# Two-layer hybrid backbone step: weight products in native float32 from sixteen landing slots, instead of three float32r products of split operands

## The chip, the cores and the metric

The kernel runs on one core of one Trainium2 chip. Its engines are TensorE (PE: matrix products, with a weight-load stream of its own, PEld), VectorE (DVE), ScalarE (ACT), GpSimd (POOL) and SyncE (SP, which here only issues DMAs). The metric is the device time of one execution in microseconds, lower is better. It is the median of several runs.

## The reference, cut to what matters

Two streams share the weights: 128 context tokens and 256 latent tokens, 384 rows in three tiles of 128. There are two layers. For each of them the reference computes

```
h  = RMSNorm(x) * (1 + scale1) + shift1            # modulation rows from silu(c) @ w_mod
z  = h @ w_in                                      # 1024 -> 7680 columns
y_a = gMLP gating, y_b = differential attention (8 heads), y_c = real 2-D DFT
merged = sum_b sigmoid(g_b) * (y_b @ w_br_b)
x += gate1 * (merged @ w_out)
h2 = RMSNorm(x) * (1 + scale2) + shift2
a = silu(h2 @ w_g[e]) * (h2 @ w_u[e]);  y += gates[:, e] * (a @ w_d[e])   # 16 experts, each token uses 2
x += gate2 * y
```

Inputs, weights and outputs are float32. The weight products are those with w_in, w_br_a, w_br_b, w_br_c, w_out, w_e_gate, w_e_up and w_e_down. The expert products work on at most 128 gathered rows per expert (a second pass for fuller experts stands in the program behind a flag).

## The kernel before, in words

**The stream of weights.** SP loads all weights into a ring of RAW = 6 slots `raw`, 512 KB each. One slot is a "pair": two blocks of 128 rows by 512 columns. The table CHUNKS (`lay_stream`) fixes the order: for each layer 84 dense pairs (36 for w_in without the gates, 24 for its gate columns, 16 for w_br_a, w_br_c and w_br_b, 8 for w_out), then modulation chunks, then 192 expert pairs (12 an expert: 4 gate, 4 up, 4 down). SP waits before each load until the slot's former content is released.

**The split.** A product in float32r (a 4-byte type that TensorE takes in a faster, less exact mode) is not exact enough here, so each operand is written as high + low part. ACT copies a landed pair to `wh` (dense) or `wxh` (experts), which rounds it to float32r. The low part is raw minus high: POOL computes `wl` for dense pairs (L1949), DVE computes `wxl` for expert pairs (L2466). Activations are split the same way: `hTh`/`hTl`, and the halves of `yaT`, `ycT`, `ybT`, `mT`, `xeT`, `eaT` and `oes`; ACT writes the high half and DVE the low half. `mm3` (L606) then issues three matrix products into the same PSUM bank: high·high, high·low, low·high. Rings of 3 dense and 6 expert pairs hold the parts.

**Dense part.** For each pair PE multiplies 2 blocks with 3 token tiles: six products of 128x128 by 128x512. `dense()` is a generator; the rest of the layer is written by hand around `pump(n)`, which issues n pairs between the small steps (DFT, gating, the eight attention heads), so that PE has work while ACT and DVE handle softmax and norms. Those steps themselves already use native float32: L886 and L896 (DFT), L952 (scores), L980 (values), L639 (modulation).

**Experts.** For each expert PE turns the 128 gathered rows (8 transposes, L615), multiplies with 8 gate/up pairs, turns the activation (4 transposes) and multiplies with 4 down pairs: 24 products an expert. The result rows are scattered to memory, except those of the last two experts, which stay in `oes` (high and low) and are put back to token order by PE at L1316 (6 sums of four float32r products at each layer's end). After a layer PE runs 30 filler products (`spin`, L620) while DVE closes the residual.

**Order of the work.** It is written out by hand, one program per engine; semaphores tie them. Nothing is scheduled by costs. The expert loop has its experts 4 to 11 in a hardware loop.

Of the kernel before, what the change touches and what calls it, by code (L numbers as in the profile page):

```python
# [12 lines left out]
P = 128  # L25
# [13 lines left out]
RAW = 6  # L39
FILL_ROUTER = (4, 4, 4, 6, 16)  # L40
RING = 3
RING_MOE = 6
# [21 lines left out]
POOL_Q = ()  # L64
# [21 lines left out]
def lay_stream():  # L86

    chunks, low, counts, dense, moe = [], [], {}, [], []
# [4 lines left out]
    def add_pairs(names):  # L93
        for name in names:
            chunks.append(("pair", len(low)))
            counts[name] = counts.get(name, 0) + 1
            low.append((name, counts[name]))

    for l in range(DEPTH):
        for i, n in enumerate(FIRST_ORDER if l == 0 else ()):  # L100
            for half in range(2):
                if not in_own_buffer(0, n, half):
                    add_mod(0, n, half)
            if i == 1:
                add_pairs(["lo_pool"] * FIRST_PAIRS)
        dense.append((len(low) if l else 0, len(chunks)))
        for d in range(PAIRS_DENSE - (FIRST_PAIRS if l == 0 else 0)):
            add_pairs(["lo_pool"])
# [4 lines left out]
        moe.append((len(low), len(chunks)))  # L113
        for q in range(0, PAIRS_EXPERT * NE, 2):
            add_pairs(["lo_pool" if i % PAIRS_EXPERT in POOL_Q else "lo_dve" for i in (q, q + 1)])
    return chunks, low, dense, moe


CHUNKS, LOW, _DENSE, _MOE = lay_stream()
# [22 lines left out]
assert PAIRS_EXPERT % RING_MOE == 0 and PAIRS_EXPERT % RAW == 0 and PAIRS_DENSE % 2 == 0  # L142
# [10 lines left out]
def bank_of(u):  # L153
# [18 lines left out]
AUX_ROUNDS = R_NORM2  # L172
ROW = D + 2 * NE
CLEAR_AT = 20
LOOSE = NE - 2
# [9 lines left out]
    full_even=KD // 2, full_odd=KD // 2, hT_hi=KD, hT_ready=KD,  # L185
    tile_turned=2 * NT, tile_front=NT, tile_back=NT, tok_acc=1, back_acc=2 * NT, row_copied=2 * NT,
    aux_ready=AUX_ROUNDS, aux_free=AUX_ROUNDS,
    in_evac=N_IN, gate_evac=3 * 6, br_evac=3 * 6, out_evac=2,
    v_sumsq=1, v_meansq=1, v_root=1, vn_done=1, ya_tok=1, ya_hi=4, ya_ready=4,
    yc_hi=4, yc_ready=4, dft_copied=4,  # L190
# [5 lines left out]
    yb_hi=HEADS, yb_ready=HEADS, merged_done=6, mT_hi=KD, mT_ready=KD, x_mid=NT,  # L196
    logit_acc=1, logit_copied=1, score_done=1, mask_done=1, slot_acc=1, slot_done=2, flag_ready=1,
    h2_copied=NT, h2_out=16 * (NT + 1), gate_ready=1,
    pick_ready=PICKED, idx_acc=PICKED, idx_ready=PICKED, table=16 * (2 * NT + 2), pickT_ready=2, scattered0=16 * LOOSE // 2, scattered1=16 * LOOSE // 2, zeroed=16 * 6, parts_in2=16 * 2, parts_added=NT, X_acc=NE + 1, xe_hi=NE + 1, xe_ready=NE + 1,
    gathered0=16 * NE // 2 + 32, gathered1=16 * NE // 2 + 32, silu_done=NE,  # L200
    a_done=NE, eT_acc=NE, eT_hi=NE, eT_ready=NE, out_hi=NE + 1, out_ready=3,
# [2577 lines left out]
```

## Time and profile before

| what | value |
|---|---|
| median of 3 runs | 1650.97 us (1650.15 to 1654.37) |
| span of the profiled execution | 1646.0 us |
| PE busy | 1567.6 us, 95% of the span |
| DVE / ACT / POOL busy | 1047.2 / 923.8 / 530.5 us |
| mean granted TensorE clock | 0.984 |
| DMA moved | 381.77 MB, mean 232 GB/s |

The page gives the profiled execution by its span alone, 1646.0 us from the first to the last instruction; the median of the runs is 5.0 us above it. The two expert stages lie at about 523 to 825 us and 1335 to 1625 us; the rest is the start and the dense stages. The 40 slices of the page show PE at 8 or 9 tenths nearly everywhere, the DMA engines at 9 tenths in the start and the expert stages and at 3 to 6 in the dense ones.

A matrix product's duration in the trace includes its way through the array, so the durations of two following products overlap. What one costs is read from the distance between two starts.

### The profile page before, as it was taken

What the parts mean: (1) busy time and instruction counts of PE and PEld (TensorE: products, weight loads), DVE (VectorE), ACT (ScalarE), POOL (GpSimd) and SP (SyncE); (2) the same over time, 40 slices, a digit from 0 to 9 for tenths busy, and PEclk for the clock granted to TensorE, in tenths of its full rate; (3) what the DMA queues carried; (4) which work ended last, traced back from release to release, by engine and by line L of the source; (5) the groups of instructions that cost most, each with busy time, mean ns of one, the idle gap of its engine ahead of it and who ended that gap; (6) DMA issues with size and microseconds to landing.
All of it is one profiled execution on the core that took longest, in us unless ns stands there. A gap on an engine that the chain in (4) does not pass through costs nothing.

```text
span 1646.0 us, 21287 instructions
## 1 busy us (share of the span) xinstructions
PE 1567.6 (95%) x7693; PEld 1234.8 (75%) x7693; DVE 1047.2 (64%) x1385; ACT 923.8 (56%) x1284; POOL 530.5 (32%) x271
## 2 busy tenths in 40 slices
PE   7999999989999999999889999999999989999996
PEld 4677778877775887888676777787767778888885
DVE  2226546673355898998862357377433479899998
ACT  3343445434335788888644343444353458888893
POOL 2344554444532111111234445444445131111112
PEclk9999999999998999999999999999999999999998
DMA  9765343344359999999946543422443469999995
GB/s 363 265 199 167 115 128 91 102 130 143 115 174 334 344 385 362 370 377 364 368 170 210 187 154 112 133 90 89 144 147 111 157 224 379 378 368 378 381 368 205
DMA packets 153822, 381.77 MB, mean 232 GB/s; under 512 B 21060, under 2 KB 26886, under 8 KB 153724
## 3 DMA queue, kind: packets, MB, share of 16 engines
q1 hardware_dynamic: 122704, 325.32, 56.2%
q10 hardware_dynamic: 20140, 36.56, 6.3%
q0 software_dynamic: 10880, 18.59, 3.1%
q8 instruction: 60, 0.98, 0.2%
q14 instruction: 38, 0.31, 0.1%
HBM read 378.55 MB, written 27.93 MB: 247 GB/s over the span
## 4 chain that ended last, share of the span: by engine, by line
PE 70%; DVE 12%; DMA 10%; ACT 5%; issue 2%; ACTq 0%; SPq 0%; POOL 0%; DVEq 0%; POOLq 0%
PE ps L606 56%; PE ps L615 4%; DVE wxl L2466 4%; DMA raw<-w_e_down 4%; DMA raw<-w_e_up 3%; PE ps L639 2%; PE ps L952 2%; ACT wxh L1826 1%; DMA own<-w_mod 1%; PE ps L980 1%; PE ps L886 1%; DVE uv L2241 1%; ACT wh L1331 1%; PE ps L658 1%; PE ps L650 1%
## 5 line engine op out<-in xcount | busy, mean ns | idle before, releaser
L1949 POOL TENSOR_TENSOR wl<-raw,wh 128x1024 fp32r<-128x1024 f32 x168 | 409.8, 2443 | 531.7 <-ACT wh L1331 531.5
L2466 DVE TENSOR_TENSOR wxl<-raw,wxh 128x1024 fp32r<-128x1024 f32 x384 | 454.5, 1220 | 55.2 <-ACT wxh L1826 52.5
L1826 ACT ACTIVATE wxh<-raw 128x1024 fp32r<-128x1024 f32 x384 | 402.6, 1061 | 92.4 <-DMA raw<-w_e_down 35.4
L606 PE MATMUL ps<-wxh,xeT 128*128 128x512 f32 x1024 | 341.3, 399 | 4.0 <-issue 2.5
L1331 ACT ACTIVATE wh<-raw 128x1024 fp32r<-128x1024 f32 x168 | 176.7, 1056 | 227.6 <-PE ps L606 223.2
L606 PE MATMUL ps<-wh,hTh 128*128 128x512 f32 x720 | 293.2, 407 | 5.9 <-DVE hTl L2088 3.3
L606 PE MATMUL ps<-wh,hTl 128*128 128x512 f32 x720 | 281.9, 392 | 0.0
L606 PE MATMUL ps<-wl,hTh 128*128 128x512 f32 x720 | 281.5, 391 | 0.0
L606 PEld LDWEIGHTS ps<-wxh,xeT 128*128 128x128 f32 x1024 | 193.3, 189 | 46.8 <-issue 4.3
L606 PE MATMUL ps<-wxl,xeT 128*128 128x512 f32 x512 | 199.9, 390 | 0.0
L606 PEld LDWEIGHTS ps<-wh,hTh 128*128 128x128 f32 x720 | 135.7, 188 | 40.7 <-issue 7.9
L606 PEld LDWEIGHTS ps<-wh,hTl 128*128 128x128 f32 x720 | 135.6, 188 | 29.6
L606 PEld LDWEIGHTS ps<-wl,hTh 128*128 128x128 f32 x720 | 135.8, 189 | 27.5 <-issue 0.5
L606 PE MATMUL ps<-wxh,eaT 128*128 128x512 f32 x480 | 153.2, 390 | 0.0
L606 PEld LDWEIGHTS ps<-wxl,xeT 128*128 128x128 f32 x512 | 96.9, 189 | 18.5 <-issue 0.5
L606 PEld LDWEIGHTS ps<-wxh,eaT 128*128 128x128 f32 x480 | 90.1, 188 | 18.7
L606 PE MATMUL ps<-wxl,eaT 128*128 128x512 f32 x240 | 93.4, 389 | 0.0
L1984 POOL DMA_INDIRECT part_rows<-oe_row_odd,slot_table x12 | 13.0, 1085 | 188.6 <-ACT oe_row_odd L1853 188.6
L606 PE MATMUL ps<-wh,mT 128*128 128x512 f32 x192 | 61.4, 397 | 0.0
L606 PE MATMUL ps<-wh,ybT 128*128 128x512 f32 x192 | 61.1, 393 | 0.0
L1671 ACT ACTIVATE aT<-ps 128x512 f32<-128x512 f32 (+1 forms) x32 | 17.4, 545 | 75.3 <-PE ps L615 75.3
L1984 POOL DMA_INDIRECT part_rows<-oe_row_even,slot_table x10 | 10.9, 1094 | 144.7 <-ACT oe_row_even L1853 144.7
(282 smaller groups left out, 2177.3 us busy)
## 6 DMA issues: line engine op xcount, KB each, us to landing
raw<-w_e_gate SPq DMA_DIRECT2D x128, 512.0 KB, 6.5
raw<-w_e_up SPq DMA_DIRECT2D x128, 512.0 KB, 5.8
raw<-w_e_down SPq DMA_DIRECT2D x128, 512.0 KB, 5.5
raw<-w_in SPq DMA_DIRECT2D x120, 512.0 KB, 3.7
own<-w_mod ACTq DMA_DIRECT2D x27, 1024.0 KB, 7.6
raw<-w_mod SPq DMA_DIRECT2D x36, 512.0 KB, 5.1
raw<-w_br_b SPq DMA_DIRECT2D x16, 512.0 KB, 3.8
raw<-w_out SPq DMA_DIRECT2D x16, 512.0 KB, 3.8
```

The lines of the kernel that those rows point to most:

```text
L606: ins = pe.matmul(out, act_hl[i], w_hl[j], start=start and n == 0, stop=stop and n == 2)
L615: return pe.transpose(out, in_, ident[0:n, 0:n])
L639: last = pe.matmul(ps[32 * j:32 * j + 32, bank, :], cs[:, 4 * half + j, :], w[:, j, :], start=half == 0, stop=half == 1 and not (n in GATE ...
L650: last = pe.matmul(ps[:, bank, at0 + 2 * k:at0 + 2 * k + 2], modrow[:, slot, k * P:(k + 1) * P], sel2[:, :], start=True, stop=True)
L658: pe.matmul(ps[:, bank, :], selb[:, g, :], modrow[:, slot, :], start=True, stop=True).then_inc(sem("gate_acc"), 1)
L952: last = pe.matmul(out, qT[rows, t * P:(t + 1) * P], keys, start=True, stop=True)
L1331: act.activation(wh[:, p % RING, :, :], raw[:, c % RAW, :, :], ACT.Copy).then_inc(sem("hi_done"), 1)
L1671: act.activation(aT[:, 4 * i:4 * i + n, :], ps[:, 3, 0:n * P].rearrange("p (k n) -> p k n", k=n), ACT.Copy).then_inc(sem("aT_copied"), 1)
L1826: act.activation(wxh[:, q % RING_MOE, :, :], raw[:, place, :, :], ACT.Copy).then_inc(sem("hi_done"), 1)
L1949: pool.tensor_tensor(wl[:, p % RING, :, :], raw[:, PAIR_CHUNK[p] % RAW, :, :], wh[:, p % RING, :, :].bitcast(F32), ALU.subtract).then_inc( ...
L1984: pool.indirect_dma_start(part_rows[:, :], bass.IndirectOffsetOnAxis(ap=index, axis=0), oe_rows[k % 2][:, :], None, bounds_check=last_part ...
L2466: dve.tensor_tensor(wxl[:, q % RING_MOE, :, :], raw[:, expert_chunk(l, 0, q)[0], :, :], wxh[:, q % RING_MOE, :, :].bitcast(F32), ALU.subtr ...
```

## The change

Every weight product becomes one native float32 `matmul` whose moving operand is the landed slot itself. The split parts and their rings go, and with them all the operations on ACT, DVE and POOL that made them. An activation is now written once: even blocks by DVE, odd blocks by ACT for the norm, `ybT` and `mT`; DVE alone for `ycT` and `yaT`; ACT alone for `xeT`, `eaT` and `oes`. A slot is released when PE has used it (`pair_used`), and PE waits for the landing itself. The room goes to 16 landing slots. The small loads of layer 0 stay behind the sixth pair; in layer 1 they stand behind the sixteenth. The expert loop is written out for all 16 experts. The product that puts the last two experts' rows back is native too. The number of filler products is unchanged.

```
-RAW = 6
+RAW = 16
-        def mm3(out, act_hl, w_hl, start, stop):
-            for n, (i, j) in enumerate(T3):
-                ins = pe.matmul(out, act_hl[i], w_hl[j], start=start and n == 0, stop=stop and n == 2)
-            return ins
         def wait_pair(p):
-            pe.wait_ge(sem(LOW[p][0]), LOW[p][1])
+            c = PAIR_CHUNK[p]
+            pe.wait_ge(landed[c % RAW], landed_at(c))
+        def pair(p):
+            return raw[:, PAIR_CHUNK[p] % RAW, :, :]
...
-                                last = mm3(ps[:, base + t, :], (hl[0][:, c], hl[1][:, c]),
-                                           (wh[:, p % RING, i, :], wl[:, p % RING, i, :]),
-                                           start=k == 0, stop=k == 2 * pairs - 1)
+                                last = pe.matmul(ps[:, base + t, :], act[:, c], pair(p)[:, i, :],
+                                                 start=k == 0, stop=k == 2 * pairs - 1)
...
-                for odd in range(2):
-                    for s in range(2):
-                        last = pe.matmul(ps[:, LAST_BANKS[u], :], pickT[:, odd, t, :], oes[odd][:, s, half * W:(half + 1) * W],
-                                         start=odd == 0 and s == 0, stop=odd == 1 and s == 1)
+                for odd in range(2):
+                    last = pe.matmul(ps[:, LAST_BANKS[u], :], pickT[:, odd, t, :], oes[odd][:, half * W:(half + 1) * W],
+                                     start=odd == 0, stop=odd == 1)
...
-                pool.tensor_tensor(wl[:, p % RING, :, :], raw[:, PAIR_CHUNK[p] % RAW, :, :],
-                                   wh[:, p % RING, :, :].bitcast(F32), ALU.subtract).then_inc(sem("lo_pool"), 1)
...
-                dve.tensor_tensor(wxl[:, q % RING_MOE, :, :], raw[:, expert_chunk(l, 0, q)[0], :, :],
-                                  wxh[:, q % RING_MOE, :, :].bitcast(F32), ALU.subtract).then_inc(sem("lo_dve"), 1)
```

On PE, the first dense products of layer 0, before the change (L615 turns the normed rows, L606 is `mm3`):

```order
23 L615 MATMUL ps<-ident,xn 128x128 x3
24 L606 MATMUL ps<-wh,hTh 128x512
25 L606 MATMUL ps<-wl,hTh 128x512
26 L606 MATMUL ps<-wh,hTl 128x512
27 L606 MATMUL ps<-wh,hTh 128x512
28 L606 MATMUL ps<-wl,hTh 128x512
29 L606 MATMUL ps<-wh,hTl 128x512
```

The same place after the change, and ahead of it the DFT product of the kernel before, which is native already:

```order
289 L886 MATMUL ps<-dft_lat,f_in 128x512 x2
```

```order
15 L571 MATMUL ps<-ident,xn 128x128 x3
16 L754 MATMUL ps<-raw,hTn 128x512 x3
22 L571 MATMUL ps<-ident,xn 128x128 x3
23 L754 MATMUL ps<-raw,hTn 128x512 x3
24 L606 MATMUL ps<-sel_133,modrow 128x2 x4
25 L571 MATMUL ps<-ident,xn 128x128 x3
```

Nine instructions a block become three. The DFT step is two instructions in the program at each of its eight places.

On DVE, the end of layer 0's expert stage before the change (`ae` is the gated activation, `wxl` a weight's low part, `pickT` the matrix that puts rows back):

```order
524 L2507 TENSOR_TENSOR ae<-ps,sg 128x512
525 L2466 TENSOR_TENSOR wxl<-raw,wxh 128x1024
526 L2484 CAST slot_token<-slot_table 128x1
527 L2485 TENSOR_SCALAR pickT<-iota,slot_token 128x384
528 L2466 TENSOR_TENSOR wxl<-raw,wxh 128x1024 x2
529 L2512 TENSOR_TENSOR eaT_last<-ps,eaT_last 128x512
530 L2518 SCALAR_TENSOR_TENSOR oe_even<-ps,slot_gate,oe_even 128x1024
531 L2484 CAST slot_token<-slot_table 128x1
532 L2485 TENSOR_SCALAR pickT<-iota,slot_token 128x384
533 L2596 TENSOR_TENSOR y<-y,gbc 128x1024
```

and after it:

```order
368 L2300 TENSOR_TENSOR ae<-ps,sg 128x512 x2
369 L2279 CAST slot_token<-slot_table 128x1
370 L2280 TENSOR_SCALAR pickT<-iota,slot_token 128x384
371 L2279 CAST slot_token<-slot_table 128x1
372 L2280 TENSOR_SCALAR pickT<-iota,slot_token 128x384
373 L2349 TENSOR_TENSOR y<-y,gbc 128x1024
```

The low parts of the last activation and of `oe_even` no longer stand between the last gated activation and the residual on DVE.

## Rows read from the trace of the kernel before

**Rows 1.** Page, busy time, share of the span, instructions:
```profile
PE 1567.6 (95%) x7693; PEld 1234.8 (75%) x7693; DVE 1047.2 (64%) x1385; ACT 923.8 (56%) x1284; POOL 530.5 (32%) x271
```

**Rows 2.** Stages: length, busy (instructions) of each engine, clock, DMA share, GB/s:
```profile
core 0: us, PE busy (x) PEld busy (x) DVE busy (x) ACT busy (x) POOL busy (x), PEclk, DMA share, GB/s
668.00:805.00 137.00, 137.00 (x645) 113.83 (x644) 125.92 (x123) 117.48 (x124) 17.88 (x16) 1.00 0.98 370
805.00:845.00 40.00, 28.71 (x136) 23.27 (x134) 31.24 (x42) 12.96 (x21) 9.98 (x8) 0.87 0.53 196
523.30:825.00 301.70, 291.92 (x1346) 239.09 (x1344) 269.30 (x269) 242.27 (x259) 54.55 (x42) 0.99 0.98 367
1335.00:1624.50 289.50, 288.03 (x1339) 237.33 (x1339) 266.93 (x265) 239.91 (x254) 52.03 (x41) 0.99 0.97 366
```

**Rows 3.** Groups of PE products of a low part: busy us, mean ns, idle:
```profile
L606 PE MATMUL ps<-wl,hTh 128*128 128x512 f32 x720 | 281.5, 391 | 0.0
...
L606 PE MATMUL ps<-wxl,xeT 128*128 128x512 f32 x512 | 199.9, 390 | 0.0
```

**Rows 4.** Timeline of PE, start us, duration us, in both kinds of stage:
```profile
301.65 0.39 PE L606 MATMUL ps<-wh,hTh 128*128 128x512 f32 x1
...
302.33 0.39 PE L606 MATMUL ps<-wh,hTh 128*128 128x512 f32 x1
...
599.91 0.62 PE L606 MATMUL ps<-wxh,xeT 128*128 128x512 f32 x2
...
600.59 0.62 PE L606 MATMUL ps<-wxh,xeT 128*128 128x512 f32 x2
```

**Rows 5.** Timeline, a native product, PE and its weight loads:
```profile
112.00 1.98 PE L886 MATMUL ps<-dft_lat,f_in 128*128 128x512 f32 x4 [0.49 <-ACT mcol L1368]
...
112.54 0.19 PEld L886 LDWEIGHTS ps<-dft_lat,f_in 128*128 128x128 f32 x1 [0.24 <-issue]
112.97 0.19 PEld L886 LDWEIGHTS ps<-dft_lat,f_in 128*128 128x128 f32 x1 [0.24 <-issue]
```

**Rows 6.** All instructions of line L886: duration min/median/max, first and last start:
```profile
L886 PE MATMUL ps<-dft_lat,f_in x32: 590/592/697, 112.0 to 960.7; 128*128 128x512 f32 x32
```

**Rows 7.** Page, costliest groups, splits of the weights: busy us, mean ns, idle:
```profile
L1949 POOL TENSOR_TENSOR wl<-raw,wh 128x1024 fp32r<-128x1024 f32 x168 | 409.8, 2443 | 531.7 <-ACT wh L1331 531.5
L2466 DVE TENSOR_TENSOR wxl<-raw,wxh 128x1024 fp32r<-128x1024 f32 x384 | 454.5, 1220 | 55.2 <-ACT wxh L1826 52.5
L1826 ACT ACTIVATE wxh<-raw 128x1024 fp32r<-128x1024 f32 x384 | 402.6, 1061 | 92.4 <-DMA raw<-w_e_down 35.4
```

**Rows 8.** Waits of PE in total us, times, longest us:
```profile
PE ps L1316 <- DVE oe_odd L2662: 9.1, 2, 4.9
PE ps L615 <- DVE mT L2352: 6.4, 6, 1.5
...
PE ps L606 <- DVE eaT_last L2512: 5.8, 2, 4.7
PE ps L615 <- DVE e_odd L2307: 5.0, 2, 2.5
...
PE ps L914 <- DVE uv L2252: 2.4, 2, 1.2
```

**Rows 9.** Timeline, all engines, end of layer 0's expert stage:
```profile
811.38 0.39 PE L606 MATMUL ps<-wxh,eaT 128*128 128x512 f32 x1
...
816.45 0.80 PE L606 MATMUL ps<-wxh,eaT_last 128*128 128x512 f32 x1 [4.68 <-DVE eaT_last L2512]
...
829.23 0.80 PE L1316 MATMUL ps<-oe_even,pickT 128*128 128x512 f32 x2 [4.15 <-DVE oe_odd L2662]
...
836.28 6.86 PE L620 MATMUL ps<-ident 128*128 128x128 f32 x60
...
841.18 0.69 DVE L2676 TENSOR_TENSOR x<-x,y 128x512 f32<-128x512 f32 x1
...
844.50 0.33 PE L615 MATMUL ps<-ident,xn 128*128 128x128 f32 x1 [0.95 <-DVE xn L2081]
```

More of the change, by code:

```diff
@@ L63 @@
 PAIRS_EXPERT = 12
-POOL_Q = ()
 HEAD = 8
@@ L86, in lay_stream, with add_pairs @@
 def lay_stream():
-    chunks, low, counts, dense, moe = [], [], {}, [], []
+    chunks, dense, moe = [], [], []
+    pairs = [0]
     def add_mod(l, n, half):
         chunks.extend([("mod", (l, n, half))] * 2)
[L93 to L97, printed above, removed]
+    def add_pairs(n):
+        for _ in range(n):
+            chunks.append(("pair", pairs[0]))
+            pairs[0] += 1
     for l in range(DEPTH):
@@ L104, in lay_stream @@
             if i == 1:
[L105 to L108, printed above, removed]
+                add_pairs(FIRST_PAIRS)
+        dense.append((pairs[0] if l else 0, len(chunks)))
+        add_pairs(PAIRS_DENSE - (FIRST_PAIRS if l == 0 else 0))
         for b in beside_router(l):
@@ L112, in lay_stream @@
                     add_mod(*b, half)
[L113 to L119, printed above, removed]
+        moe.append((pairs[0], len(chunks)))
+        add_pairs(PAIRS_EXPERT * NE)
+    return chunks, dense, moe
+CHUNKS, _DENSE, _MOE = lay_stream()
 DENSE0, DENSE_CHUNK0 = [p for p, _ in _DENSE], [c for _, c in _DENSE]
@@ L412, in second_pass, with every_expert @@
         eng.end_ifs()
-    def expert_loop(eng, expert):
-        for e in range(4):
-            expert(e, e)
-        with eng.Fori(0, (NE - 8) // 4) as i:
-            for k in range(4):
-                expert(i * 4 + (4 + k), k)
-        for e in range(NE - 4, NE):
+    def every_expert(expert):
+        for e in range(NE):
             expert(e, e % 4)
     def is_expert(e, n):
-        return isinstance(e, int) and e == n
+        return e == n
     landed = [sem(f"chunk_landed{i}") for i in range(RAW)]
@@ L560, in load_down @@
                     src = w_ed[bass.ds((l * NE + e) * W + i * P, P), :].rearrange("p (k n) -> p k n", k=2)
-                sp.dma_start(raw[:, place, :, :], src).then_inc(landed[place], 16)
+                slot_free(c)
+                sp.dma_start(raw[:, c % RAW, :, :], src).then_inc(landed[c % RAW], 16)
             for i in range(HEAD):
-                if i < RAW:
-                    for name, value in released(MOE_CHUNK0[l] + i - RAW).items():
-                        sp.wait_ge(sem(name), value)
-                else:
-                    split(l, 0, i - RAW)
                 load_up(0, i, i)
@@ L1265, in tensor_program @@
             head()
-            expert_loop(pe, expert)
+            every_expert(expert)
             def turn(e, b):
@@ L1636, in scalar_program @@
                           qk[:, :, 1, 0, :]).then_inc(sem("kv_out"), 16)
-            assert done[0] == DENSE0[l] + PAIRS_W_IN + RING
-            def beside(n):
-                for _ in range(n):
-                    hi(done[0])
-                    done[0] += 1
             def copy_q(h):
@@ L2099, in norm_cols @@
                         first_columns(1)
                     for g, c in ((0, slice(0, P)), (1, slice(P, T))):
-                        ins = dve.tensor_scalar(full[:, 0, c], aux(r)[:, c], scl[:, which, k, g:g + 1],
-                                                shf[:, which, k, g:g + 1], ALU.mult, ALU.add)
-                    ins.then_inc(sem("full_even"), 1)
-                    if k and not halfway:
-                        low(k - 1)
-                    low(k)
-                low(KD - 1)
```

574 lines of the change are left out of this document (188 added, 386 removed).

## The prediction, made before the changed kernel was run

> **What bounds the kernel now.** I read the page's busy times first. PE is busy 1567.6 of 1646.0 us, DVE 1047.2, ACT 923.8, POOL 530.5 [rows 1]. So PE is idle for 78.4 us in all, and no other engine comes near. The one thing that could deceive is the expert stage, where the DMA engines are at 0.98 as well and DVE is busy 126 of 137 us. The table by stages answers it: between 668 and 805 us PE is busy 137.00 of 137.00 us at full clock [rows 2]. PE sets the pace there too, with DMA and DVE close behind. I then asked the timeline what one weight product costs PE. The same block's high product starts again after 302.33 - 301.65 = 0.68 us in the dense stage and 600.59 - 599.91 = 0.68 us in the expert stage [rows 4]. That is three float32r products at 0.227 us each. Their durations of 0.39 us overlap and say nothing of the price. Both stages have the same step, so neither waits for data inside a run of products.
>
> The splits are off this path. POOL, DVE and ACT spend 409.8, 454.5 and 402.6 us on the weights' parts [rows 7], and at the price of 0.68 us a product PE hardly ever waits for them. The table of PE's waits [rows 8] names small things at the seams: 9.1 us for the low part of `oe_odd`, 6.4 for `mT`, 5.8 for `eaT_last`, 5.0 for the softmax result, 2.4 for the gMLP input.
>
> **The products.** A layer has 84 dense pairs of six products and 192 expert pairs of two, 504 + 384 = 888, both layers 1776. The trace bears this out: each product has exactly one record with a weight's low part, 720 with `hTh` (60 of the 84 pairs) and 512 with `xeT` (128 of the 192) [rows 3].
>
> A native product of the same shape, 128x128 by 128x512, is there in the DFT step. The program holds two such instructions at each of eight places, and the trace has 32 records, not 16 [rows 6]. A native product is thus two records. Their weight loads start 112.97 - 112.54 = 0.43 us apart, and four records take 1.98 us, of which the longest alone is 0.70: (1.98 - 0.70) / 3 = 0.427 a record [rows 5, 6]. The step from the first product to the second, which has another weight, lies among these four and costs nothing extra. So a product will cost 2 x 0.4275 = 0.855 us in place of 0.68, that is 0.175 more: 1776 x 0.175 = +310.8 us. Fewer instructions, but more time in the array.
>
> Rows that put the last experts' results back (L1316): 24 places where two float32r products (2 x 0.227 = 0.454) become one native of 0.855: 24 x 0.401 = +9.6 us.
>
> **What is removed elsewhere.** The split work on ACT, DVE and POOL, 1267 us of busy time in rows 7 alone, is worth nothing by itself: it lies beside PE's products, which get longer. Its worth is only in the idle time of PE:
> - End of layer 0's experts [rows 9]. Before, 811.8 us (the last ordinary product) to 843.1 us (the end of the fillers) are 31.3 us, with waits of 4.7 and 4.2 and products at half clock after the first (the stage's mean clock is 0.87 [rows 2]). Now DVE no longer has the low parts to make, ACT copies `eaT_last` while PE multiplies for expert 14, and the first half of the last row block is copied while PE computes the second. PE then needs 16 x 0.855 + 12 x 0.855 + 6.9 for the fillers, which are unchanged: 30.8 us. The sum above charged 16 x 0.175 + 12 x 0.401 = 7.6 us here, and the real change is -0.5, so 8.1 come off. DVE's last sum, which now ended at 841.9, will be done before the fillers are. The fillers take the place of that wait: most of DVE's earlier finish is lost in them. Only the waits for the normed rows (0.95 in rows 9, and one like it) go: 1.9.
> - End of layer 1's: the waits 4.9 and 5.8 - 4.7 = 1.1 [rows 8], 6 us.
> - The expert stage itself took 301.7 us in layer 0 and 289.5 in layer 1 [rows 2] for the same work. Of the 12.2 us between them 3.6 are the `eaT_last` wait, and 8.6 are a stuttering start where landing, high part and low part follow each other. With 16 slots landed in advance and no split I take 5 off; in layer 1, 3.
> - `mT`: the transposes of a third block wait for high and low part one after the other (6 waits, 6.4 us). One copy on one of two engines remains: 4.4 off. The gMLP wait, 2.4, is behind five pairs, each of which now lasts 6 x 0.175 = 1.05 us longer: all of it off.
> - Attention: the 5.0 us on the softmax result and as much in smaller waits stand behind a pair or two of products, which get 1.05 us longer each; 5 off.
> - Norm starts, `yaT` and the rest: 78.4 less the 28.7 named in rows 8 are 49.7 us, mostly the first loads and filler seams, which stay. The norm step loses two of its three stages: 8 off.
>
> Together 8.1 + 1.9 + 6 + 8 + 4.4 + 2.4 + 5 + 8 = 43.8, taken as 44. Its bounds: 0, with 10 us of new waits on landings, and at the other end all idle time, 78.4, plus the whole loss by the clock (the mean granted was 0.984: at most 26 us), 104.
>
> **New waits.** PE now waits for the landing itself, with nothing in between, and 16 slots lie ahead of it. SP waits for PE's release; behind its wait stand only later loads, and in layer 1 the small loads. The expert stage moved its weights at a DMA share of 0.98 in 301.7 us. It will last about 301.7 + 384 x 0.175 - 10 = 359 us, share 0.82. So DMA is no bound. At the start DMA is, but the order of the transfers is the same. I count nothing.
>
> **Sum.** 1646.0 + 310.8 + 9.6 - 44 = 1922 us for the span. The median of the runs was 5 us above the profiled span, which gives **1927 us**, 16.7% slower.
>
> **The rivals.**
> A. *A native product costs half as much as I say (faster).* If only one record of 0.43 us a product fell on PE in a long stream, it would be cheaper than the triple. The DFT steps are short runs between other work, which is what leaves room for this. Against it: 32 records for 16 instructions, and steps of 0.43 between all of them. It would give 0.25 x 1776 = 444 us less, but the expert stages (591 us, share 0.98) could not fall below 0.98 x 591 = 579, where the products alone would allow 591 - 192 = 399; that takes 180 back: 1646 - 444 - 44 + 180 + 5 = 1343. It decides from a product price of 0.68 + (44 - 10) / 1776 = 0.70 us downwards. The Trainium skill, page "Perfetto Trace Analysis", section "Engine Utilization", speaks for this rival: it puts the array's output at 307.2 G elements a second and halves it for FP32_LOW_HIGH, by which 65,536 elements would be 427 ns a product and the sum an estimated 1776 x 0.427 = 758 us for all products. The page "FP8 and Floating Point Precision" of the Trainium skill, section "TensorE Precision Notes", has true FP32 as four passes through the array, which is twice that. The rows of L886 agree with the second, and with the first if its figure is for a record.
> B. *The expert stages absorb their part.* Their DMA share of 0.98 and DVE at 126 of 137 us speak for a common bound, whose slack the longer products would fill. Then 768 x 0.175 = 134 us fall away: 1793. Against it stands the step of 0.68 inside the stage, equal to the dense one.
> C. *Long native streams cost more than the short ones*: a weight load of 0.19 us [rows 5] that is no longer hidden between two products, or a clock that falls. Half such a load on each product is 0.095 x 1776 = 169 us: 2096. Against it: the second product of rows 5 started on time.
> D. *None of the idle time goes*, because fillers and chains on DVE and ACT, which the change does not touch, take it: 1927 + 44 = 1971.
>
> **Chances.** My forecast 0.80, A 0.04, B 0.03, C 0.06, D 0.07. Around the forecast the price of a product is open by 0.005 us (9 us), and the idle time by some 25 us. The range 1896 to 1958 us holds the forecast's case but for its edges, and leaves the rivals out. A measurement of this kernel can tell 0.3%, about 5 us. Faster by more than that is A alone, 0.04; within it 0.01; slower 0.95.
>
> **What would show it.** In the new trace the products with `raw` as weights must be 3552 records, starts 0.43 us apart, PE busy over 97%, idle time near 35 us; the expert stages near 359 and 353 us, with the DMA share down at 0.8; no wait of PE at the end of a layer's experts over 1 us, but the fillers whole. POOL's busy time must fall below 150 us. The forecast is wrong in its core if the step between two products is not 0.855 us, and wrong in a term if PE's idle time stays at 78 us or a wait on `raw` appears.

## The result, and the profile after

The changed kernel takes **1904.0 us** (median; 1902.32 to 1904.56 in 4 runs) against 1650.6 us for the kernel before, run beside it: a ratio of 1.1533, 95% interval 1.1511 to 1.1556. It is 15.3% slower. 1927 was forecast with a range of 1896 to 1958, so the time lies in the range, 23 us under the forecast.

The page of the profiled execution, answering to [rows 1] (busy us, share of the span, instructions; the span is 1902.4 us against 1646.0):

```profile
PE 1868.3 (98%) x5917; PEld 902.5 (47%) x5917; DVE 412.0 (22%) x897; ACT 358.0 (19%) x684; POOL 97.8 (5%) x103
...
L754 PE MATMUL ps<-raw,hTn 128*128 128x512 f32 x1440 | 635.3, 594 | 1.7 <-ACT vv L1454 1.7
L1140 PE MATMUL ps<-raw,xeT 128*128 128x512 f32 x1024 | 457.2, 595 | 0.8 <-DVE slot_dest L2288 0.5
```

DVE has lost 635 us of work, ACT 566 and POOL 433, and PE has 1776 instructions fewer. Nothing of that shows in the time, since PE carries the chain and is busy 301 us longer. 1440 and 1024 records for the 720 and 512 products of [rows 3] are two for each product.

What a product costs is read in a stretch without a wait. Timeline of PE, start us, duration us, in the middle of layer 0's experts and at their end:

```profile
704.17 7.03 PE L1151 MATMUL ps<-raw,eaT 128*128 128x512 f32 x16
711.04 1.88 PE L1140 MATMUL ps<-raw,xeT 128*128 128x512 f32 x4
...
952.42 7.03 PE L1151 MATMUL ps<-raw,eaT_last 128*128 128x512 f32 x16
959.28 1.02 PE L1278 MATMUL ps<-oe_even,pickT 128*128 128x512 f32 x2
```

Sixteen records take 711.04 - 704.17 = 6.87 us from the first start to the next group's, 0.429 each, 0.859 a product. A single record is shown with 0.59 us, of which the last 0.16 lies under its successor. The sixteen records on `eaT_last` give the same: line 1278 starts 959.28 - 952.42 = 6.86 after them. Before, the step from product to product was 0.68 [rows 4].

The stages, answering to [rows 2]: the middle of layer 0's expert stage, and the end of each layer (length, busy us and instructions of each engine, clock, DMA share, GB/s):

```profile
700.00:850.00 150.00, 150.00 (x412) 71.48 (x411) 5.92 (x14) 22.73 (x27) 14.14 (x14) 1.00 0.88 304
...
952.00:980.00 28.00, 28.00 (x130) 17.72 (x129) 19.71 (x30) 8.84 (x16) 5.59 (x3) 1.00 0.59 217
...
1862.00:1902.40 40.40, 34.93 (x85) 15.40 (x83) 20.59 (x23) 3.68 (x5) 10.28 (x9) 0.99 0.33 120
```

In the expert stage PE is now the only engine that is full: DVE fell from 126 of 137 us to 6 of 150, and the DMA share from 0.98 to 0.88. At the end of layer 0, where PE had been busy 28.7 of 40 us at a mean clock of 0.87 [rows 2], it works without a gap and at full clock.

PE's waits, answering to [rows 8] (us in all, times, longest):

```profile
PE ps L571 <- DMA crow<-c_ctx: 6.3, 1, 6.3
PE ps L595 <- DMA own<-w_mod: 4.1, 1, 4.1
PE ps L595 <- DMA raw<-w_mod: 3.7, 2, 3.1
PE ps L571 <- DMA xg<-h_rows,slot_index: 3.3, 2, 2.3
...
PE ps L571 <- DVE mT L2158: 1.3, 4, 0.3
```

The waits on the low parts of `oe_odd` and `eaT_last` are gone, those on the softmax result and the gMLP input have left the head of the list (the four were 22.3 us in [rows 8]), and `mT` fell from 6.4 to 1.3. What is left at the top are landings. The second row is the one that grew, and I had not foreseen it; before, it was:

```profile
PE ps L639 <- DMA own<-w_mod: 1.2, 2, 1.0
```

PE's idle time is 1902.4 - 1868.3 = 34.1 us, where it had been 78.4.

Last, where the time went, place by place. The table is worked out from the starts of PE's first and last product of each place in both traces (us). "At 0.175" is what the forecast's price charges there: 0.175 for each product, 0.401 for each put-back. The wait in front of the put-back is counted with the put-back.

```
place                                   before   after   change   at 0.175   won back
up to the first product                   27.9    27.1     -0.8        0        0.8
layer 0, dense products (504)            496.8   577.3    +80.5      +88.2      7.7
layer 0, router and 16 products           16.1    18.7     +2.6       +2.8      0.2
layer 0, experts (352 products)          263.4   322.0    +58.6      +61.6      3.0
layer 0, last 16 products                 20.9    14.3     -6.6       +2.8      9.4
put-back, fillers, next layer's norm      25.9    19.6     -6.3       +4.8     11.1
layer 1, dense products (504)            484.1   556.2    +72.1      +88.2     16.1
layer 1, router and 16 products           13.8    15.1     +1.3       +2.8      1.5
layer 1, experts (352 products)          262.5   322.0    +59.5      +61.6      2.1
layer 1, last 16 products                 13.2    14.3     +1.1       +2.8      1.7
put-back and the end                      21.5    15.8     -5.7       +4.8     10.5
sum                                     1646.1  1902.4   +256.3     +320.4     64.1
```

### The profile page after: what moved, and what is told of

The parts are those of the page before. It is cut to its first block, busy times and chain, and to the rows that moved or that the text cites. A ratio compares the mean times of both kernels' runs of the same rounds, so it can differ in the third digit from the quotient of the medians.

```text
span 1902.4 us, 14815 instructions
## 1 busy us (share of the span) xinstructions
PE 1868.3 (98%) x5917; PEld 902.5 (47%) x5917; DVE 412.0 (22%) x897; ACT 358.0 (19%) x684; POOL 97.8 (5%) x103
## 4 chain that ended last, share of the span: by engine, by line
PE 95%; DMA 2%; ACT 1%; DVE 1%; issue 0%; SPq 0%; ACTq 0%; DVEq 0%; POOLq 0%
PE ps L754 43%; PE ps L1140 23%; PE ps L1151 12%; PE ps L571 5%; PE ps L767 2%; PE ps L595 2%; PE ps L908 1%; PE ps L936 1%; PE ps L576 1%; DMA own<-w_mod 1%; PE ps L842 1%; PE ps L606 1%; PE ps L1278 1%; PE ps L614 1%; DMA raw<-w_mod 1%; PE ps L852 1%
## 5 line engine op out<-in xcount | busy, mean ns | idle before, releaser
L754 PE MATMUL ps<-raw,hTn 128*128 128x512 f32 x1440 | 635.3, 594 | 1.7 <-ACT vv L1454 1.7
L1140 PE MATMUL ps<-raw,xeT 128*128 128x512 f32 x1024 | 457.2, 595 | 0.8 <-DVE slot_dest L2288 0.5
L754 PEld LDWEIGHTS ps<-raw,hTn 128*128 128x128 f32 x1440 | 268.9, 191 | 313.3 <-issue 310.7
L1140 PEld LDWEIGHTS ps<-raw,xeT 128*128 128x128 f32 x1024 | 190.7, 191 | 216.7 <-issue 216.0
L1151 PE MATMUL ps<-raw,eaT 128*128 128x512 f32 x480 | 211.2, 592 | 0.0
L1151 PEld LDWEIGHTS ps<-raw,eaT 128*128 128x128 f32 x480 | 91.0, 190 | 113.9 <-issue 113.9
L754 PE MATMUL ps<-raw,ybT 128*128 128x512 f32 x192 | 83.7, 592 | 0.0
L1693 ACT ACTIVATE xeT<-ps 128x1024 f32<-128x1024 f32 x30 | 30.7, 1024 | 111.3 <-PE ps L571 111.3
L754 PE MATMUL ps<-raw,yaT 128*128 128x512 f32 x96 | 42.5, 592 | 0.0
L754 PE MATMUL ps<-raw,ycT 128*128 128x512 f32 x96 | 42.5, 592 | 0.0
L754 PE MATMUL ps<-raw,mT 128*128 128x512 f32 x96 | 41.9, 592 | 0.0
L767 PE MATMUL ps<-raw,mT 128*128 128x512 f32 x96 | 41.5, 592 | 0.0
```

What stands on the lines that cost most here:

```text
L754: last = pe.matmul(ps[:, base + t, :], act[:, c], pair(p)[:, i, :], start=k == 0, stop=k == 2 * pairs - 1)
L767: last = pe.matmul(ps[:, 3 + t, :], mT[:, k, c], pair(p + q)[:, i, :], start=k == 0, stop=k == KD - 1)
L1140: last = pe.matmul(ps[:, 2 + i // 4, :], xeT[:, k % 2, j, :], pair(p)[:, n, :], start=j == 0, stop=j == KD - 1)
L1151: last = pe.matmul(ps[:, bank, :], src[:, j, :], pair(p)[:, n, :], start=j == 0, stop=j == 3)
L1693: act.activation(xeT[:, k % 2, :, :], ps[:, 0:2, :].rearrange("p b (k n) -> p (b k) n", n=P), ACT.Copy).then_inc(sem("xe_copied"), 1)
```

## The experiments

My theory after the result: the price of the native product (0.858 against 0.68) is the whole of the loss, and it is real in any surroundings; some 60 us of waits and of low clock came back at the seams, about half of it at the two layer ends (9.4 + 11.1 + 1.7 + 10.5 = 32.7 of 64.1). The rivals: the slots matter more than I gave them, or the price is one of this order of instructions, or the layer ends got faster for another reason than the low parts. Each group of experiments ran beside the kernel before on one chip; the ratios are against it.

**1. The change with 6 slots instead of 16.**

```diff
-RAW = 16
+RAW = 6
```

> The changed kernel with 6 landing slots in place of 16, nothing else. Theory 1 (the added time is PE's price of a product, 0.854 us in place of 0.681, and what came back is the idle time that the split parts made): the slots count for nothing, since a pair now lasts 5.1 us on PE and lands in about 4 us; 1900 to 1908 us. In particular the new 4.1 us wait of PE on own<-w_mod near 78 us goes, if it comes from the deep backlog of w_in loads ahead of it on the shared DMA engines. Rival (the 16 slots are what gave the idle time back): the expert stages stutter again at their start, 1915 us or more.

Measured: 1910.4 us, ratio 1.1600 (1.1568 to 1.1631). That is just above the 1900 to 1908 expected. In the sum the slots are worth about 0.7%; with 6 slots the native kernel is 16% slower than the kernel before. PE's waits (us, times, longest):

```profile
PE ps L595 <- DMA raw<-w_mod: 7.0, 3, 3.7
PE ps L1151 <- DMA raw<-w_e_down: 6.4, 5, 2.0
```

The second row is a wait for the landing of expert weights that 16 slots do not have. But at one place the 6 slots are better: the first 84 products take 93.6 us with them, 101.1 with 16. Hence experiment 5. So the 0.7% is a difference of two effects. By the starts of the products in both traces, 16 slots lose 7.5 us there and win 8.3 us between the layers, 6.2 in the rest of layer 1's dense products and 5.0 at the end. In the middle of the expert stages they change nothing: 352 products take 322.0 us with 6 and with 16, in both layers.

**2. Native products with the split kept.** The kernel before, with the triple replaced by one native product of the two high parts, so that each product leaves out what the low parts add; ACT, DVE and POOL still make all the parts.

```diff
-            for n, (i, j) in enumerate(T3):
-                ins = pe.matmul(out, act_hl[i], w_hl[j], start=start and n == 0, stop=stop and n == 2)
-            return ins
+            return pe.matmul(out, act_hl[0].bitcast(F32), w_hl[0].bitcast(F32), start=start, stop=stop)
```

> The kernel before with all its split work, rings, waits and 6 slots; only the three float32r products of mm3 are replaced by one native float32 product of the two high parts (the low parts are made but not used, so the result lacks them). It has PE's new price without anything being removed elsewhere, and without the native put-back. Theory 1: 1651 + 1776 x 0.173 = 1958, less what longer products now cover at the seams; 1925 to 1950 us, that is 30 to 45 us above the changed kernel less its put-back price of 9.6. Rival (removing the splits is worth nothing, longer products cover all idle time anyway): 1904 - 9.6 = about 1894 us.

Measured: 1927.3 us, ratio 1.1699 (1.1667 to 1.1732). The price is there with all the split work beside it, and the step between records is the same 0.429. The distance to the changed kernel is 1.1699 - 1.1533 = 0.017, 27 us, but that is not the worth of leaving the split out alone: this kernel also has 6 slots, the float32r put-back and the hardware loop of the kernel before. Against experiment 1, which has 6 slots as well, it is 0.010, 16 us, and experiment 8 gives 5 to 8 us to the put-back. The waits that only the split makes stay in this trace:

```profile
PE ps L613 <- DVE mT L2350: 6.4, 6, 1.5
...
PE ps L605 <- DVE eaT_last L2510: 5.5, 2, 4.4
```

**3. and 4. One and three bf16 products in place of a native one.** The changed kernel with every weight product taken on the upper 16 bits of both operands as bf16, once (3) or three times the same (4). Both leave out the lower 16 bits, and 4 adds the same product three times; they are run for their time alone.

```diff
-                    last = pe.matmul(ps[:, bank, :], src[:, j, :], pair(p)[:, n, :], start=j == 0, stop=j == 3)
+                    last = mmr(ps[:, bank, :], src[:, j, :], pair(p)[:, n, :], start=j == 0, stop=j == 3)
```
where `mmr` issues one product, or three, on `.bitcast(bfloat16)[:, 1::2]` of both operands.

> The changed kernel with each weight product issued once as a bfloat16 product of the upper halves of the same float32 words (lower halves left out), same loads, same slots. It takes PE's price down to about 0.22 us a product. Theory 1: the time falls by far more than the price of the change, to the floor of the loads: 381.5 MB at some 370 GB/s is 1030 us, and with the router and the small steps 1080 to 1200 us. If something other than PE held the changed kernel, it would stay above 1500 us.

> The changed kernel with each weight product issued as three bfloat16 products of the upper halves (the sum is thus three times a coarse product): PE's price of about the old kernel's, 3 x 0.22 = 0.66 us, without any split work and with 16 slots. Theory 1: 1904 - 1776 x (0.854 - 0.66) = 1560 us, but the expert stages cannot get under their loads (each about 295 us at the old DMA share of 0.98), so 1560 to 1600 us: the split work and the 6 slots cost the old kernel 50 to 90 us. Rival (splits cost PE nothing): 1630 to 1650 us.

Measured: 1276.2 us (ratio 0.7749, 2 runs) with one, 1601.5 us (0.9726, 0.9699 to 0.9754) with three. A bf16 record steps by 0.225 us, as a float32r record does (0.227). Three of them cost 0.675 a product, 0.68 being the price before, and with nothing split this is 2.7%, 45 us, faster than the kernel before. About 9 us of it are the 0.005 a product. Another part lies in PE's own records, where I had not looked. Timeline of PE in the kernel before, in an expert:

```profile
603.55 1.11 PE L615 MATMUL ps<-ident,xg 128*128 128x128 f32 x8
604.41 0.48 PE L606 MATMUL ps<-wxh,xeT 128*128 128x512 f32 x1
604.73 0.39 PE L606 MATMUL ps<-wxl,xeT 128*128 128x512 f32 x1
```

After the transposes the first float32r record steps by 0.32 us and not 0.227. Each trace has 180 such runs of weight products between other work. In the kernel before, the first step of a run is 0.315 in the median, the next three 0.231 to 0.236; over the first eight steps of all runs that is 18.7 us more than the step of 0.227 would give (steps over 0.13 us too long, which are waits or low clock, left out). In experiment 4 the same sum is 1.0 us, in the changed kernel 2.0. So 17.7 of the 45 us are this. What makes a float32r run start slowly no run here shows. The remaining 18 us are the split's waits, the 16 slots and the native put-back together, since kernel 4 has all that the changed kernel has.

From three to one the span falls by 326 us, where 1776 x 0.45 = 799 would fall if PE alone decided. With one, PE waits (us, times, longest):

```profile
PE ps L571 <- DMA raw<-w_e_up: 82.5, 95, 1.6
PE ps L571 <- DMA raw<-w_e_down: 61.7, 115, 2.8
PE ps L600 <- DMA own<-w_mod: 53.6, 17, 7.4
PE ps L571 <- DMA raw<-w_e_gate: 27.4, 59, 0.7
```

In the middle of layer 0's expert stage (length, busy us and instructions of each engine, clock, DMA share, GB/s):

```profile
400.00:500.00 100.00, 67.80 (x206) 22.87 (x207) 5.07 (x12) 19.37 (x24) 12.13 (x12) 0.72 1.02 406
```

I had expected 1080 to 1200 and was too low. There the landings set the pace now, with the DMA share at 1.02 and the granted clock down to 0.72 where PE keeps waiting (0.832 in the mean of the run). The dense products are another case: between 672 and 900 us PE is busy 186 of 228 us at a DMA share of 0.66. Of the step from three products to one less than half reached the time, 326 of 799 us; this is the kind of floor that rival A of the prediction counted on.

**5. Sixteen slots, but a short lead at the start.** The first 40 chunks are loaded only 6 ahead.

```diff
-            if c >= RAW:
-                name, value = released(c - RAW)
+            lead = 6 if c < 40 else RAW
+            if c >= lead:
+                name, value = released(c - lead)
```

> The changed kernel with its 16 slots, but the first 40 weight chunks are loaded only 6 chunks ahead of their use, and all later ones 16. My theory (the deep lead at the start puts many chunks of w_in ahead of the first layer's small weights on the DMA engines, which costs the wait of 4.1 us on w_mod at 80 us): that wait goes, the stretch from the first product to the 84th falls from 101.1 to about 94 us as with 6 slots, and the whole to about 1897 us. Rival (with 6 slots the start was shorter for another reason, such as the total space or the order of transfers): the stretch stays at 101 us and the time at 1904 us.

Measured: 1893.6 us, ratio 1.1488 (1.1458 to 1.1518), below both 16 slots (1.1533) and 6 (1.1600), though its interval touches that of 16. Against experiment 1 the deep ring is then worth 0.011, some 18 us. The profiles show it more sharply: the span is 1894.0 against 1902.4, and 7.5 of the 8.4 us lie in the first 84 products (93.6 against 101.1). Timeline of PE in the changed kernel, then in this one:

```profile
77.54 1.06 PE L595 MATMUL ps<-own,cs 128*32 128x512 f32 x8
82.67 1.93 PE L595 MATMUL ps<-own,cs 128*32 128x512 f32 x8 [4.06 <-DMA own<-w_mod]
```

```profile
77.08 1.92 PE L596 MATMUL ps<-own,cs 128*32 128x512 f32 x16
78.93 1.05 PE L607 MATMUL ps<-sel,modrow 128*128 128x2 f32 x8
```

The DMA issues between 60 and 80 us (instructions, KB each, median us from issue to landing), in the same order:

```profile
raw<-w_in SPq DMA_DIRECT2D x10, 512.0 KB, 15.1
own<-w_mod ACTq DMA_DIRECT2D x2, 1024.0 KB, 12.4
```

```profile
raw<-w_in SPq DMA_DIRECT2D x5, 512.0 KB, 7.1
own<-w_mod ACTq DMA_DIRECT2D x2, 1024.0 KB, 8.8
```

With the long lead SP issues twice as many loads of weights in those 20 us, which nobody needs yet, and ACT's loads of `w_mod`, which PE needs at once, take 12.4 us in place of 8.8. The order of the loads was indeed the same; how early they are issued, and so how many run beside `w_mod`, was not.

**6. The put-back alone native, in the kernel before.** `oe_even`, `oe_odd` and `pickT` float32, DVE's low parts of them gone, the weights still split.

```diff
-                    for s in range(2):
-                        last = pe.matmul(ps[:, LAST_BANKS[u], :], pickT[:, odd, t, :], oes[odd][:, s, half * W:(half + 1) * W],
-                                         start=odd == 0 and s == 0, stop=odd == 1 and s == 1)
+                    last = pe.matmul(ps[:, LAST_BANKS[u], :], pickT[:, odd, t, :], oes[odd][:, half * W:(half + 1) * W],
+                                     start=odd == 0, stop=odd == 1)
...
-            last_lo(0)
             add_parts(1)
-            last_lo(1)
```

> The kernel before with one part of the change: only the rows that put the last two experts' results back (L1316) are native. oe_even and oe_odd have one float32 part, DVE's low parts of them are gone, and PE waits for ACT's copy. The weights keep their two float32r parts. My theory (the wait on oe_odd and the low clock behind it are what the change won at the layer ends): 24 products get 0.40 us longer each, +9.6; the waits of 4.2 and 4.9 us on the low part of oe_odd fall to under 2 us in all, and the stretch of half clock behind them to full clock, 5 to 10 us: 1640 to 1647 us, 4 to 10 less than before. Rival (the put-back is a plain exchange, and the clock's loss comes from the eaT_last wait, which stays here): the waits go, the price comes, 1648 to 1653 us, no change.

Measured: ratio 1.0005 (0.9978 to 1.0033), no change; my theory had asked for 4 to 10 us. The wait on `oe_odd` is gone as expected, but PE stands in the same place for longer. Timeline:

```profile
822.43 0.39 PE L606 MATMUL ps<-wxh,eaT_last 128*128 128x512 f32 x1
...
822.86 0.69 ACT L1909 ACTIVATE oe_odd<-ps,slot_gate 128x512 f32<-128x512 f32 x1 [1.97 <-PE ps L606]
...
830.28 2.07 PE L1316 MATMUL ps<-oe_even,pickT 128*128 128x512 f32 x2 [7.46 <-issue]
```

"issue" means that PE waited for nothing that the profile shows. ACT's copy, the last thing it needs, ended at 823.55. Between its last product and the put-back PE's program jumps over the second pass. The queue q8 carries instruction code; here are its packets between 827.8 and 829.2 us (queue, packets, MB, share):

```profile
q1 hardware_dynamic: 65, 0.11, 23.4%
q8 instruction: 1, 0.02, 5.2%
```

Between 824.0 and 827.8 us no packet of it starts, and the DMA engines are full with the next layer's weights. This packet ends at 829.05 and PE starts at 830.28, 1.2 us later. The traces show that distance twice more: in the kernel before a packet of q8 ends at 828.00 and the put-back starts at 829.23, and in experiment 7 one ends at 825.42 and PE goes on at 826.62, after a short stand amid the put-back. That PE waits for its own code is what this speaks for. That q8 is PE's queue the traces don't say, and no experiment of mine took the code away, so it is not shown. It also means that part of the 4.15 us that [rows 9] put down to `oe_odd` may have had a second cause all along: DVE's last low part was done at 827.95 + 0.75 = 828.70, 0.53 us before PE went on.

**7. The last expert's down products native as well.** Experiment 6, and the 8 products a layer on `eaT_last` straight from the landed slots, `eaT_last` one copy by ACT.

```diff
+                if halves:
+                    c = MOE_CHUNK0[l] + e * PAIRS_EXPERT + q
+                    pe.wait_ge(landed[c % RAW], landed_at(c))
+                    for n in range(2):
+                        j = 2 * (i % 2) + n
+                        last = pe.matmul(ps[:, 6 + i // 2, :], eaT_last[:, j, :], raw[:, c % RAW, n, :],
+                                         start=j == 0, stop=j == 3)
```

> The kernel h1_native_putback, and the down products of a layer's last expert (4 weight pairs, 8 products a layer) native too, straight from the landed slots: no split of these pairs, and eaT_last is one copy by ACT in place of a high part and a low part. My theory: 16 products get 0.175 us longer each, +2.8 us; the waits of 4.7 and 1.1 us on eaT_last shrink to ACT's copy (0.7 to 1.5 us each), and the half clock behind the first goes: 1635 to 1643 us, 3 to 6 less than h1 and 8 to 15 less than before. Rival (the wait is for the accumulation of all of expert 15's gate and up, not for the low part): the wait stays at 4 us or more, 1643 to 1650 us.

Measured: 1646.1 us, ratio 0.9987 (0.9959 to 1.0015), no change that can be told, where I had expected 1635 to 1643. Both waits are gone, PE is busy 29.8 of 33 us between 811 and 844 us where it had been 23.6 (windows of this kernel, then of the kernel before):

```profile
811.00:844.00 33.00, 29.83 (x125) 18.17 (x124) 21.02 (x30) 8.32 (x14) 10.51 (x8) 0.99 0.60 225
```

```profile
811.00:844.00 33.00, 23.64 (x113) 19.47 (x111) 25.58 (x32) 9.23 (x16) 7.53 (x3) 0.84 0.48 183
```

And still the first transpose of layer 1 starts at the same time as before (843.25 and 843.22 us), now behind a wait:

```profile
833.89 6.86 PE L622 MATMUL ps<-ident 128*128 128x128 f32 x60
...
843.25 0.44 PE L617 MATMUL ps<-ident,xn 128*128 128x128 f32 x1 [2.49 <-DVE xn L2097]
```

So the end of a layer has two limits of almost one length: PE's products, and the sums over the experts' rows on DMA, POOL, DVE and ACT that lead to `xn`. Taking PE's waits away wins nothing while the second stands. In the changed kernel the second is nearly covered. DVE's sum of the first rows that came back through memory, in this kernel and then in the changed one:

```profile
827.90 3.25 DVE L2603 TENSOR_TENSOR x<-x,y 128x1024 f32<-128x1024 f32 x1
```

```profile
955.80 3.26 DVE L2350 TENSOR_TENSOR x<-x,y 128x1024 f32<-128x1024 f32 x1
```

It ends 8.4 us after PE's first put-back product in experiment 7 (831.15 against 822.70), and 0.2 us before it in the changed kernel (959.06 against 959.28). The last rows that go through memory are expert 13's. From the end of its products to the put-back PE takes 959.28 - 930.94 = 28.3 us in the changed kernel and 822.70 - 798.54 = 24.2 in experiment 7, which is 4.2 of these 8.7 us. Another 2.8 are ACT's: it takes up the expert's result 0.2 us after PE in the changed kernel (931.14), and 3.0 after it, behind copies for the split, in experiment 7 (801.51). The last 1.7 lie on the way through memory and POOL. So the longer products and the missing split both have their part in it.

**8. The put-back back in float32r, in the changed kernel.** The reverse of the diff of experiment 6, applied to the changed kernel: two float32r products a put-back, DVE makes the low parts.

> The changed kernel with one part undone: the rows that put the last two experts' results back (L1278) are float32r again, two products on a high part by ACT and a low part by DVE, as in the kernel before. Everything else stays native, 16 slots. Theory 1 (the put-back lies on PE's path and the wait for DVE's low part comes back, half clock behind it): 24 products get 0.40 us shorter, -9.6; a wait on oe_odd of 1.5 to 4 us comes back at each layer end, with some half clock, +4 to +10: 1898 to 1904 us, within 0.3% of the changed kernel. Theory 2 (the native put-back was plainly dearer): no wait of over 1 us, 1893 to 1896 us. Theory 3 (the layer end is bound by the sums on POOL and DVE and not by PE, as h1 and h2 let one think): PE waits for the first xn of layer 1 instead, and only layer 1's end gains: about 1900 us.

Measured: 1909.4 us, ratio 1.1580 (1.1550 to 1.1609); the profiled span is 1910.5, 8.1 longer. No theory had it right: the shorter products make the kernel slower, by 5 us in the medians and by 8 in the ratios, whose intervals touch, and in the profiled spans. 5.8 us of the 8.1 lie between layer 0's last product and layer 1's first, 1.1 at the end. Timeline of PE and DVE:

```profile
960.33 0.75 DVE L2405 SCALAR_TENSOR_TENSOR oe_odd<-ps,slot_gate,oe_odd 128x512 fp32r<-128x512 f32 x1 [1.53 <-issue]
961.23 1.19 PE L1279 MATMUL ps<-oe_even,pickT 128*128 128x512 f32 x2 [2.97 <-DVE oe_odd L2405]
...
968.10 6.86 PE L576 MATMUL ps<-ident 128*128 128x128 f32 x60
976.08 0.33 PE L571 MATMUL ps<-ident,xn 128*128 128x128 f32 x1 [1.11 <-DVE xn L1903]
...
979.55 3.62 PE L576 MATMUL ps<-ident 128*128 128x128 f32 x16
```

Twelve put-backs at 0.401 less are 4.8 us, and PE is through with them only 1.5 us earlier (968.10 against 969.59), after a wait of 2.97 and some records at the lower clock (1.2 GHz). DVE's low parts stand in the same row as its sums, so `xn` comes later, PE waits for it three times, and the second fillers run at the lower clock: 3.62 us against 1.95.

**9. Eight filler products instead of 38 at the start of layer 1**, in the changed kernel.

```diff
-FILL_LAYER = (30, 8)
+FILL_LAYER = (6, 2)
```

> The changed kernel with 8 instead of 38 filler products (16 instead of 76 records) at the start of layer 1. The fillers take 6.86 + 1.95 us there. Theory (they now stand in front of normed rows that are ready late: the third is done at 976.01 us where the fillers end at 976.28): the transposes wait for the third row block, so only the second group gains: 1.5 to 2 us less, 1902 us, with a wait on xn of 5 us in place of the first fillers. Rival (fillers are on the path whole): 6 to 7 us less, 1897 us.

Measured: 1904.4 us, ratio 1.1552 (1.1523 to 1.1581), the same as with all of them (1.1533); 1902 was expected. Layer 1's first product comes 0.6 us earlier after layer 0's last, and the next 84 take 1.1 us more. PE waits for `xn` in the fillers' place:

```profile
PE ps L571 <- DVE xn L1902: 4.2, 3, 2.4
```

The fillers were no cost in the changed kernel either; the prediction had them right in that they fill a time that is set elsewhere.

## Why the prediction was right, and where it was off

**The price of a product: right.** Forecast 0.855 from four records of the DFT step [rows 5, 6], measured 0.858. Count and price were nearly the whole of the loss: 1776 x 0.175 = 310.8 us, and 9.6 for the put-back. Two records for each native product, both on PE, in dense and expert stages alike. This ends rival A, whose rule from the Trainium skill ("Perfetto Trace Analysis", "Engine Utilization": half the output rate for FP32_LOW_HIGH) gives an estimated 427 ns for 65,536 elements: the trace agrees with that figure for one record, 429 ns, and a native product has two. The other rule of the Trainium skill ("FP8 and Floating Point Precision", "TensorE Precision Notes": true FP32 takes four passes) fits: 0.858 is 3.8 times the 0.225 of a bf16 record in experiment 4. Rival C falls too: in the expert stages' 646 steps from one product straight to the next, the longest is 0.861 us, and the mean clock rose. Rival D, that none of the idle time goes, falls with the 44.3 us below.

**What the change was worth beside its price: a term was missing.** From the starts of all records, the median step from product to product rose from 0.680 to 0.858, by 0.178 and not 0.175, which is 5.3 us more over 1776. Yet the 352 products in the middle of an expert stage became only 58.6 and 59.5 us longer, 0.167 and 0.169 each. The forecast said of the split work that "its worth is only in the idle time of PE", and that was not so. The old kernel's runs of float32r products began slowly (experiments 3 and 4): 18.7 us in all, of which 2.0 are left. These 16.7 us lay in PE's busy time, where the four rows of [rows 4], taken from the middle of runs, could not show them.

**The expert stages: right.** 359 and 353 us were forecast, 355.0 and 351.4 came (the rows of the table from the router to the last 16 products); DMA share 0.87 and 0.86 over the two stages where 0.82 was forecast. Rival B is dead: the 704 products in the middle of the stages absorbed 5 us, where B had 134 for the whole. The forecast gave part of the stages' gain to the 16 slots; experiment 1 shows that the slots had no part in the stages' start or middle: with 6 of them the router with its 16 products takes 17.7 us in layer 0 and the 352 products 322.0.

**PE's idle time: right in the sum, not in its parts.** It fell by 44.3 us, and 44 was the term. That the sum came out so close is luck, since the parts were off and some of them had lost time by the clock in them, which is not idle time:

- *End of layer 0's experts.* I multiplied 16 products on `eaT_last` by 0.855. There are 8; the trace has 16 records, two for each. The stretch from the last ordinary product to the end of the fillers takes 976.45 - 952.42 = 24.0 us and not 30.8, so 13.5 us came off there and not 8.1.
- *Low clock.* The mean granted clock rose from 0.984 to 0.993. As lost time that is at most 1646.0 x 0.016 = 26.3 us before and 1902.4 x 0.007 = 13.3 after, an estimated 13 us given back at most. I had it in the upper bound (at most 26) and, but for the end of layer 0, not in the value. At the end of layer 1 the clock had been 0.84 over 35 us, at most 5.6 us by itself; I counted only the waits there, 6, and 12.2 came back (1.7 + 10.5).
- *A new wait.* "I count nothing" for new waits was wrong: the wait on `w_mod` grew from 1.2 us to 4.1, and with what stands around it this cost the 7.5 us of experiment 5.
- *The dense stages* gave back 23.8 us, with the start 24.6, where I had 19.8 (4.4 + 2.4 + 5 + 8), in spite of that new wait.
- *The put-back.* I charged +9.6 us for it and gave it its waits back beside it. Experiment 8 has the net: native it is 5 to 8 us faster, though each product is 0.40 us longer. What it takes off DVE decides.

**The 23 us between forecast and result.** 3.4 are there because the median of the changed kernel lies 1.6 us above its profiled span and not 5. The other 19.7 are all in PE's busy time, which grew by 300.7 us where 310.8 + 9.6 = 320.4 were charged. The slow starts of the float32r runs are 16.7 of them, the price of 0.178 takes 5.3 back, and 8.3 remain, which fits the clock's at most 13; I can't split these further. The step that was off is the claim that removing the split pays only in PE's idle time. With the clock it was given 44 us, and 64 were measured (the table).

**The reasons given for the waits.** For `oe_odd` and `eaT_last` the rows named the right engine, but experiments 6 and 7 show that removing them alone wins nothing in the kernel before. The forecast took the 8.1 us for a gain of the removal. It was one of the removal together with the longer products: they cover about half of what the sums on the other engines had been late, and ACT, freed from the splits, most of the rest (experiment 7). A gain came out because the changed kernel has both.

No version ran that keeps the full arithmetic and beats the kernel before by more than its interval. The best of the native ones is experiment 5, at 1.149. The 18.7 us at the starts of the float32r runs are open to a kernel that keeps its triples, if it can make the runs longer; no run tried it.

## What to carry to other kernels

Price an instruction by the step between starts inside a run of its kind, count its records, and look at the first steps of a run by themselves: a native float32 product was two records of 0.429 us, and what the freed engines gave back, 64 us, paid a fifth of the price. Idle time of PE that lies before the end of a chain on other engines comes back only when PE has more work to put there or that chain gets shorter; before crediting it, look for who is late next. A deeper landing ring must not be filled at once where another queue has something urgent to land.

## What the runs showed of the hardware that I had not expected

- A run of float32r products starts slowly: after other work of PE its first record steps by 0.315 us (median of 180 runs), the next three by 0.231 to 0.236, the rest by 0.227. bf16 (0.227, then 0.225) and native float32 records (0.432, then 0.429) hardly do. Why stays open.
- Two queues share the DMA engines, and depth on one is delay on the other: 10 loads of 512 KB issued in 20 us instead of 5 moved another queue's 1 MB loads from 8.8 to 12.4 us.
- After a jump over a block of code PE stood for 7.5 us, waiting for nothing that the profile shows, while the DMA engines were full, and for 2.7 us in experiment 1 at the same place; in the first case a packet of the instruction queue q8 ended 1.2 us before it went on, and the same 1.2 us stand at two places of other traces. Whether it is the cause stays open.
- A bf16 record of 128x512 steps by 0.225 us and a float32r one by 0.227, the same but for 1%.
- With one bf16 product the weights' landings, not PE, set the pace in the middle of the expert stage (DMA share 1.02), and the granted clock fell to 0.72 there: the PE that waited often in this run also worked slower.
